# Three seams of a decoder layer: where constants are loaded, how rows enter the FFN, and the order of the last down units

### What does this kernel compute?

```python
def reference(x, ...):
    h = rms_norm(x, attn_pre_g)
    qkv = h @ w_qkv                      # (2048, 6144), split into q, k, v of two groups of 8 heads
    # partial rotary on q and k, then per head:
    oa = moba_attention(qa, ka, va)      # group A: causal at this length
    ob = dilated_mixture(qb, kb, vb)     # group B: three dilated branches
    mix = concatenate([rms_norm(oa, moba_out_g), rms_norm(ob, dil_out_g)])
    x = x + rms_norm(mix @ w_o, attn_post_g)
    h = rms_norm(x, ffn_pre_g)
    y = conv_glu_ffn(h, w_gate, w_up, conv_w, conv_b, w_down)   # (gelu(conv3(h Wg)) * (h Wu)) Wd
    return x + rms_norm(y, ffn_post_g)
```

### What was edited?

Start: two semaphores instead of one for the constants. The identity and the first gain column stay at the head of ScalarE's queue (`s_boot`); the other seven loads (five constants, two gain rows of 1 MB each) move to SyncE's queue, after the 24 weight units of the first quad, and are waited for before the second quad. The first transposes wait for half of x and cover two banks instead of four. The two sine activations and the sign of the sines move into the first quad.

FFN entry: ScalarE casts three units ahead instead of four before the last squares, VectorE reduces the squares before it evacuates the last chunk, one half of that evacuation lies behind the first additions, and two banks are transposed before the first unit.

End: the last four down units are multiplied first for token tile 0, then for token tile 1. PSUM is one tensor, with the banks of a tile side by side, so that two banks are squared or evacuated by one instruction of 1024 columns. Each tile has its own reduction, root, additions and stores, and the stores are shared between two queues.

```diff
+            def load_constants():
+                sp.dma_start(cols[:, KT:2 * KT], ffn_pre_g).then_inc(s_const, 16)
+                sp.dma_start(cols[:, 2 * KT:3 * KT], moba_dil_g).then_inc(s_const, 16)
+                sp.dma_start(conv_c[:, :, :], conv).then_inc(s_const, 16)
+                sp.dma_start(mask_t[:, :, :], score_mask.rearrange("g p k -> p g k")).then_inc(s_const, 16)
+                sp.dma_start(count_t[:, :, :], key_count.rearrange("g p k -> p g k")).then_inc(s_const, 16)
+                sp.dma_start(post_g[:, :], attn_post_g.to_broadcast((P, D))).then_inc(s_gain, 16)
+                sp.dma_start(ffn_g[:, :], ffn_post_g.to_broadcast((P, D))).then_inc(s_gain, 16)
             load_quad(0)
+            load_constants()
             with sp.Fori(1, QUADS - 1) as i:
                 load_quad(i)
...
         def _(act):
-            act.dma_start(ident[:, :], identity).then_inc(s_const, 16)
-            act.dma_start(cols[:, 0:KT], attn_pre_g).then_inc(s_const, 16)
-            act.dma_start(cols[:, KT:2 * KT], ffn_pre_g).then_inc(s_const, 16)
...
-            act.dma_start(ffn_g[:, :], ffn_post_g.to_broadcast((P, D))).then_inc(s_gain, 16)
+            act.dma_start(ident[:, :], identity).then_inc(s_boot, 16)
+            act.dma_start(cols[:, 0:KT], attn_pre_g).then_inc(s_boot, 16)
...
-            act.wait_ge(s_const, 16 * 7)
-            act.wait_ge(s_angle, 1)
-            nc.scalar.activation(rope_sin[:, :], angle[:, :], ACT.Sin).then_inc(s_sin, 1)
-            nc.scalar.activation(rope_cos[:, :], cos_arg[:, :], ACT.Sin).then_inc(s_sin, 1)
+            act.wait_ge(s_boot, 16 * 2)
...
                     if isinstance(i, int) and i == 0:
+                        if n == 3:
+                            act.wait_ge(s_angle, 1)
+                            nc.scalar.activation(rope_sin[:, :], angle[:, :], ACT.Sin).then_inc(s_sin, 1)
+                            nc.scalar.activation(rope_cos[:, :], cos_arg[:, :], ACT.Sin).then_inc(s_sin, 1)
                         continue
...
             quad(0)
+            act.wait_ge(s_const, 16 * 5)
...
-            high_parts_ahead(0, RING)
+            high_parts_ahead(0, RING - 1)
             c = OUT_CHUNKS - 1
             act.wait_ge(s_used, y_done(c))
             for t in range(TT):
...
                     residual_high(n, KT // 2, KT)
+                if n == 1:
+                    high_parts_ahead(RING - 1, RING)
...
+            def down_squares(t, half):
+                b = (t * OUT_CHUNKS + 2 * half) * CHUNK
+                nc.scalar.activation(square_out[:, 2 * t + half, :], psum[:, b:b + UNIT], ACT.Square,
+                                     accum_out=y_sumsq[:, t, half:half + 1]).then_inc(s_d_sq, 1)
+            act.wait_ge(s_first_rows, 1)
+            act.wait_ge(s_up_out, FT)
+            down_squares(0, 0)
+            act.wait_ge(s_d_out, 1)
+            down_squares(0, 1)
             act.wait_ge(s_used, DOWN_DONE)
-            for c in range(OUT_CHUNKS):
-                for t in range(TT):
-                    y_squares(c, t, (4 if c < 2 else 0) + 2 * (c % 2) + t, s_d_sq)
+            down_squares(1, 0)
+            act.wait_ge(s_d_out, 3)
+            down_squares(1, 1)
...
         def _(dve):
-            dve.wait_ge(s_const, 16 * 7)
+            dve.wait_ge(s_boot, 16 * 2)
...
-            for n in range(RING):
+            for n in range(RING - 1):
                 low_part((F_START + n) // RING, n % RING)
             c = OUT_CHUNKS - 1
-            for t in range(TT):
-                take_y(c, t, c * TT + t)
+            dve.wait_ge(s_y_sq, OUT_CHUNKS * TT)
             chain.link(nc.vector.tensor_reduce(sumsq[:, :], y_sumsq[:, :, :], AX_X, ALU.add))
             chain.settle()
             mean_square(D)
+            take_y(c, 0, c * TT)
             dve.wait_ge(s_rms, 4)
...
             add_y(0)
+            take_y(c, 1, c * TT + 1)
             for n in range(F_UNITS):
                 if n < KT // 2:
-                    if n % 2 == 0 and n // 2 + 1 < OUT_CHUNKS:
+                    if n in (2, 4):
...
                         add_y(n // 2 + 1)
                     residual_low(n, KT, KT)
+                    if n == 0:
+                        add_y(1)
+                if n == 1:
+                    low_part((F_START + RING - 1) // RING, (RING - 1) % RING)
...
+            def take_down(t, half):
+                b = (t * OUT_CHUNKS + 2 * half) * CHUNK
+                hs = slice(half * UNIT, (half + 1) * UNIT)
+                nc.vector.tensor_tensor(y_out[:, t, hs], psum[:, b:b + UNIT], ffn_g[:, hs],
+                                        ALU.mult).then_inc(s_d_out, 1)
+            def finish_rows(t):
+                take_down(t, 1)
+                dve.wait_ge(s_d_sq, 2 * t + 1)
+                take_down(t, 0)
+                dve.wait_ge(s_d_sq, 2 * t + 2)
+                chain.link(nc.vector.tensor_reduce(sumsq[:, t:t + 1], y_sumsq[:, t, 0:2], AX_X, ALU.add))
+                chain.settle()
+                nc.vector.tensor_scalar(var[:, t:t + 1], sumsq[:, t:t + 1], 1.0 / D, EPS,
+                                        ALU.mult, ALU.add).then_inc(s_var, 1)
+                dve.wait_ge(s_rms, 6 + t)
+                dve.wait_ge(s_d_out, 2 * t + 2)
+                for c in range(OUT_CHUNKS):
...
+                    nc.vector.scalar_tensor_tensor(out=y_out[:, t, cs], in0=y_out[:, t, cs],
+                                                   scalar=rms_row[:, t:t + 1], in1=resid[:, t, cs],
+                                                   op0=ALU.mult, op1=ALU.add).then_inc(s_res, 1)
+            dve.wait_ge(s_first_rows, 1)
+            finish_rows(0)
+            dve.wait_ge(s_used, DOWN_DONE)
+            finish_rows(1)
...
         def _(pe):
-            pe.wait_ge(s_const, 16 * 7)
+            pe.wait_ge(s_boot, 16 * 2)
...
-            for b in range(4):
-                if b == 0:
-                    for h in range(2):
-                        pe.wait_ge(s_x[h], 16 * TT)
+            pe.wait_ge(s_x[0], 16 * TT)
+            for b in range(2):
                 transpose_residual(b, 0)
...
-            pe.wait_ge(s_y_out, OUT_CHUNKS * TT)
-            for b in range(4):
+            pe.wait_ge(s_y_out, (OUT_CHUNKS - 1) * TT)
+            for b in range(2):
                 transpose_updated(b)
...
+            i = D_ITERS - 1
+            for n in range(RING):
...
+                for t in range(TT):
+                    ins = down_rows_of(n, t, False)
+                ins.then_inc(s_used, 1)
+            for t in range(TT):
+                for n in range(RING, D_UNITS):
+                    if t == 0:
+                        pe.wait_ge(s_a_lo, i * 2 + 2)
+                        pe.wait_ge(s_lo, i * D_UNITS + (D_START + n + 1))
+                    ins = down_rows_of(n, t, False)
+                    if t == 1:
+                        ins.then_inc(s_used, 1)
+                if t == 0:
+                    ins.then_inc(s_first_rows, 1)
```

More of the change, by code:

```diff
@@ L180, in layer_kernel @@
         y_out = place("y_out", [P, TT, D], at=0)
+        square_out = place("square_out", [P, 4, UNIT])
         angle = place("angle", [ROT, SEQ], at=48 * KIB)
@@ L184, in layer_kernel @@
         pos_i = place("pos_i", [ROT, SEQ], I32)
-        bank = [ctx.enter_context(nc.psum_tensor(f"bank{b}", [P, CHUNK], F32)) for b in range(8)]
+        psum = ctx.enter_context(nc.psum_tensor("psum", [P, 8 * CHUNK], F32))
+        bank = [psum[:, b * CHUNK:(b + 1) * CHUNK] for b in range(8)]
         Q_BANK, K_BANK, V_BANK, S_BANK, O_BANK = 0, 2, 4, 6, 7
@@ L192, in layer_kernel @@
         s_x = [sem(f"x_loaded{h}") for h in range(2)]
+        s_boot = sem("boot_consts_loaded")
         s_const = sem("consts_loaded")
@@ L241, in layer_kernel @@
         s_a_lo = sem("a_lo_ready")
+        s_first_rows = sem("first_token_tile_done")
         s_d_sq = sem("down_squared")
@@ L332, in _ @@
                          down_rows[:, bass.ds(i * 4 + n // 2, 1), (n % 2) * UNIT:(n % 2 + 1) * UNIT], 1)
-            for c in range(OUT_CHUNKS):
-                for t in range(TT):
-                    sp.wait_ge(s_res, c * TT + t + 1)
+            for t in range(TT):
+                for c in (0, 2):
+                    sp.wait_ge(s_res, t * OUT_CHUNKS + c + 1)
                     sp.dma_start(out_rows[:, t, c * CHUNK:(c + 1) * CHUNK],
@@ L419, in quad @@
                         if n == 8:
+                            for h in range(2):
+                                act.wait_ge(s_x[h], 16 * TT)
                             residual_sumsq()
@@ L506, in _ @@
                 down(i)
-            act.wait_ge(s_used, DOWN_DONE)
-            for c in range(OUT_CHUNKS):
-                for t in range(TT):
-                    y_squares(c, t, (4 if c < 2 else 0) + 2 * (c % 2) + t, s_d_sq)
+            def down_squares(t, half):
[7 more added lines that the diff above has]
+            down_squares(0, 1)
+            act.wait_ge(s_used, DOWN_DONE)
```

(83 more changed lines are left out.)

### What did one profiled run look like?

How to read it: one execution, slowest core, us unless ns; L and a number is a source line. 1 busy time by engine, 2 the same in 40 slices (tenths; PEclk the granted TensorE clock), 3 DMA queues, 4 the chain that set the end, 5 groups by cost and what they waited for, 6 DMA issues and landing times.

```text
span 1584.8 us, 27901 instructions
## 1 busy us (share of the span) xinstructions
PE 1506.7 (95%) x10336; PEld 1404.3 (89%) x10336; DVE 900.6 (57%) x1285; ACT 650.9 (41%) x780; POOL 182.0 (11%) x172
## 2 busy tenths in 40 slices
PE   5998989998789999999999999999999999999995
PEld 5988888887669999999999999999999888888884
DVE  4555565655456656666655666665566544545454
ACT  4443433444345434344333443443334444444442
POOL 0522324230000001111100111110011000000000
PEclk9999999999899999999999999999999999999998
DMA  8554545454354666666666666656665655655552
GB/s 278 180 166 136 162 136 171 127 171 133 112 170 125 200 185 182 184 183 177 181 186 185 179 180 184 183 175 185 185 185 174 193 189 192 191 190 192 189 193 84
DMA packets 126294, 276.31 MB, mean 174 GB/s; under 512 B 8976, under 2 KB 9776, under 8 KB 126000
## 3 DMA queue, kind: packets, MB, share of 16 engines
q1 hardware_dynamic: 124608, 272.66, 56.2%
q10 hardware_dynamic: 1648, 3.14, 0.5%
HBM read 273.67 MB, written 2.10 MB: 174 GB/s over the span
## 4 chain that ended last, share of the span: by engine, by line
issue 66%; PE 21%; DVE 5%; POOL 4%; ACT 3%; DMA 1%; ACTq 0%; POOLq 0%; DVEq 0%
POOL act_g L555 4%; PE bank L935 3%; PE bank L939 3%; PE bank L937 3%; PE bank L918 3%; PE bank L920 3%; PE bank L922 3%; ACT w_hi L361 2%; DVE w_lo L573 1%; DMA count_t<-in_key_count 1%; DVE probs L649 1%; PE bank L979 1%; ACT exps L383 1%; DVE row_max L640 1%; DVE masked L636 1%
## 5 line engine op out<-in xcount | busy, mean ns | idle before, releaser
L573 DVE TENSOR_TENSOR w_lo<-stage,w_hi 128x1024 fp32r<-128x1024 f32 x512 | 633.3, 1238 | 594.3 <-ACT w_hi L361 593.6
L361 ACT CAST w_hi<-stage 128x1024 fp32r<-128x1024 f32 x512 | 536.5, 1048 | 724.9 <-PE bank L922 423.2
L918 PE MATMUL bank<-hT_lo,w_hi 128*128 128x256 f32 x2560 | 730.7, 285 | 1.0 <-DVE w_lo L573 1.0
L920 PE MATMUL bank<-hT_hi,w_hi 128*128 128x256 f32 x2560 | 725.6, 283 | 0.0
L922 PE MATMUL bank<-hT_hi,w_lo 128*128 128x256 f32 x2560 | 725.4, 283 | 0.0
L918 PEld LDWEIGHTS bank<-hT_lo,w_hi 128*128 128x128 f32 x2560 | 492.7, 192 | 1.6 <-issue 1.2
L920 PEld LDWEIGHTS bank<-hT_hi,w_hi 128*128 128x128 f32 x2560 | 492.7, 192 | 0.4
L922 PEld LDWEIGHTS bank<-hT_hi,w_lo 128*128 128x128 f32 x2560 | 492.5, 192 | 0.0
L1089 PE MATMUL bank<-w_hi,a_hi 128*128 128x512 f32 x512 | 159.5, 393 | 0.0
L1089 PE MATMUL bank<-w_hi,a_lo 128*128 128x512 f32 x512 | 158.3, 390 | 1.0 <-DVE aT L822 1.0
L1089 PE MATMUL bank<-w_lo,a_hi 128*128 128x512 f32 x512 | 158.6, 391 | 0.0
(11 more groups left out here) (99 smaller groups left out, 820.7 us busy)
## 6 DMA issues: line engine op xcount, KB each, us to landing
stage<-in_w_gate SPq DMA_DIRECT2D x128, 512.0 KB, 3.7
stage<-in_w_up SPq DMA_DIRECT2D x128, 512.0 KB, 3.7
stage<-in_w_down SPq DMA_DIRECT2D x128, 512.0 KB, 4.7
stage<-in_w_qkv SPq DMA_DIRECT2D x96, 512.0 KB, 3.7
stage<-in_w_o SPq DMA_DIRECT2D x32, 512.0 KB, 3.8
resid<-in_x SPq DMA_DIRECT2D x4, 512.0 KB, 7.3
out<-y_out SPq DMA_DIRECT2D x8, 256.0 KB, 3.4
post_g<-in_attn_post_g ACTq DMA_DIRECT2D x1, 1024.0 KB, 14.8
```

What stands on the lines that cost most here:

```text
L361: nc.scalar.copy(w_hi[s][:, :], stage[s][:, :]).then_inc(s_hi, 1)
L573: nc.vector.tensor_tensor(w_lo[s][:, :], stage[s][:, :], w_hi[s][:, :].bitcast(F32), ALU.subtract).then_inc(s_lo, 1)
L918: nc.tensor.matmul(o, w_hi[s][:, w], hT_lo[:, k, :], start=(k == 0 and j % 2 == 0), stop=False, skip_group_check=True)
L920: nc.tensor.matmul(o, w_hi[s][:, w], hT_hi[:, k, :], start=False, stop=False, skip_group_check=True)
```

### How long did it take before?

| | |
|---|---|
| time, median of 3 runs | 1587.79 us (1587.0 to 1588.45) |
| span of the profiled execution | 1584.8 us |
| PE (matmul) busy | 1506.7 us, 95% of the span |
| VectorE busy | 900.6 us, 57% |
| ScalarE busy | 650.9 us, 41% |
| GpSimd busy | 182.0 us, 11% |
| bytes read from HBM | 273.67 MB, 174 GB/s over the span |

### What was expected?

The prediction took TensorE, busy for 95% of the span, as the limit between the seams. Savings of 8 us (start), 2.7 us (FFN entry) and 5.2 us (end) summed to 16 us, giving 1572 us, between 1567 and 1578.

### Faster or slower?

About level: a run takes 0.33% less time than it did.

| | before | after |
|---|---|---|
| time, median | 1587.24 us (1586.03 to 1588.45) | 1581.6 us (1580.65 to 1584.4) |
| ratio | | 0.9967, 95% interval 0.9956 to 0.9978 |
| span of the profiled execution | 1584.8 us | 1579.7 us |
| first transpose on TensorE | 18.55 us | 10.95 us |
| end of the last product | 1567.6 us | 1569.8 us |

The account below looks back on a forecast made before the run.

Parts of the forecast that it names:

- The first step: Between the three seams: TensorE, busy for 95% of the span, is the limit, so savings or losses reach the end unchanged.
- Start, forecast 8 us: Kernel start: TensorE waits for identity and first gain column until about 10.5 us, not 18.55 us; about 8 us saved.
- the strongest way to a slower end: Weights' queue between the first two quads: constants landing one after another hold it about 50 us; about 1599 us; slower 0.04.
- the cover that the forecast counted on: Behind the moved constants: eight buffered units at 2.9 us each cover 23 us of a held weights' queue.
- FFN entry, forecast 2.7 us: FFN entry: cast and one evacuation moved behind the addition, fewer transposes ahead; first unit starts some 2.7 us earlier.
- Two banks of transposes instead of four ahead of the first unit: FFN entry: counted among the changes that start the first unit some 2.7 us earlier.
- End, forecast 5.2 us: Behind the last product: first tile's rows complete 5.5 us earlier; tail about 12 us for 17.2, saving 5.2 us.

### Why was the prediction wrong, and where it was right?

The forecast was 1572 us (1567 to 1578): 8 us from the start, 2.7 us from the FFN's entry, 5.2 us from the end. Measured: 1581.6 us, 0.9967 of before (0.9956 to 0.9978), 5.6 us less. By the lead in the traces and the end changed alone, the start gave 0.3 us, the FFN's entry took 2.0 us, and the end gave 7.3 us. Here the lead is how much earlier ScalarE starts the same cast than in the kernel before.

**Main cause.** The first step failed: that TensorE is the limit between the three seams, so that what is saved at one reaches the end unchanged. In the first nine units (a unit is one 512 KB slot of weights) behind each entry it is not. Each of the first eight units needs a bank of transposes by TensorE, then a scaling and a cast on ScalarE and two subtractions on VectorE. The change transposes two banks ahead of the first unit instead of four, so that the cast of unit n stands behind a transpose made after unit n-2. ScalarE then has no units prepared when its two squares of the rows come (3.9 us), and TensorE waits for the low parts of units 7 and 8: 2.2 us, at both entries. Two more banks of transposes (0.9 us) stand in the stream; at the start they stood in a wait that is there anyway.

Two kernels with the banks put back show it. With four banks ahead at both entries (the second additions moved up for it) the kernel takes 1572.17 us, 0.9916 of before (0.9902 to 0.9929); with four at the start alone 1578.67 us, 0.9949 (0.9933 to 0.9966). The traces agree on the size. Between the starts of units 1 and 9, TensorE lost 3.7 to 3.8 us against the kernel before at the start in each of three traces with two banks ahead, and 3.4 us at the FFN's entry in each of three; with four banks ahead it lost nothing, in four traces at either place.

The first unit itself also ran at half rate: 5.1 instead of 2.95 us at the start, 4.3 instead of 3.3 us in the FFN. This is a second part and not the same one: with TensorE kept busy by added products the first unit at the start ran at full rate, and 3.7 us were lost all the same. How much of it the change brought is open. At the start, the kernel with the end alone changed, whose start is the old one, also ran its first unit at half rate (4.7 us). In the FFN this cost 1.0 to 2.3 us against the kernel before in three traces with the entry as changed, and 0.3 to 0.5 us in three with the old entry.

**Start, forecast 8 us.** That the wait for seven constants would shrink to the identity and one gain column at about 10.5 us was right: 10.95 us, 7.6 us earlier. At unit 14 only 0.33 us of it was left: the 8 us of the forecast's sum were 0.3 us. Beside the main cause a detail was missed: before, the table load of ScalarE (1.28 us at 11.0 us) lay in idle time; now one stands before the first scaling, which TensorE waits for (the lead at the first unit was 6.25 us and not 7.6), and one before the sines. The Trainium skill, in "ScalarE: Activation LUTs", section "What ACT_TABLE_LOAD costs", gives about 1283 ns for the load itself; the trace agrees, with 1.28 us.

**Constants in the weights' queue.** Their seven loads, moved behind the first weights, were named as the strongest way to a slower end, with 1599 us. The lead fell by 0.9 us around them, and by 0.1 to 0.8 us in the other traces with this start: the gain rows landed after 8.3 and 10.3 us and not one after another, and unit 24 was cast 5.4 us late, which the prepared units nearly covered. Here the cover that the forecast counted on was real.

**FFN entry, forecast 2.7 us.** The steps to the first unit were right: the first added rows came 2 us sooner and the first unit started 2.2 us sooner. What followed was not seen: the casts lost 2.0 us between the projection's end and the FFN's second round, where 2.7 us were to be gained. With four banks ahead they gain 2.1 us; in that trace the half-clock stretch at the entry is also about half as long, so part of this is the clock.

**"Two banks of transposes instead of four ahead of the first unit" was counted as a gain.** It is the reverse. At the start the first unit is not held by TensorE at all (it waits 3.7 us for the first low part), and with four banks it started at 16.52 us, with two at 16.63. In the FFN two banks start the first unit 0.6 us sooner, counted from the projection's end, and lose 3.4 us within nine units.

**End, forecast 5.2 us.** Right in its mechanism, and too small: 7.3 us, shown by the kernel with the end alone changed, 1580.25 us, 0.9952 (0.9936 to 0.9969). The tail fell from 17.2 to 9.9 us. VectorE was free 0.6 us after the last product (forecast 1.2), the second tile took 6.15 us (forecast 6.5), and the last stores, shared between two queues, were done 3.2 us after the last addition and not 4.3.

**What stays open.** Single traces of kernels with the same middle differ there: the lead at unit 130 against that at unit 28 changed by +0.4 us in the changed kernel, +2.8 us with four banks at the start and -3.0 us with the FFN's entry undone, in code that none of them touches. This goes with the granted clock. Short stretches at a clock of 0.50 lie between these units, three in the kernel before, three (in other places) in the changed kernel, one with four banks at the start and five with the entry undone, and the lead changes by 1.3 to 1.6 us at each that only one of two traces has. Why such a stretch comes in one execution and not in another is open. Together they are as large as one seam, which is why the seams are judged by the casts' lead across them. Whether moving the squares or the table loads alone would have been enough was not tried.

### What carries over to other kernels?

When a change starts the critical engine earlier, look at the stretch right behind the start: count how many units the helpers have ready, and which of their work depends on the critical engine itself. Work of that engine that lies in a wait (here two banks of transposes at the start) is free and buys the helpers a lead; moved behind the wait it costs its own time and the lead. To find where a gain went, follow the same event (the cast of unit n) through both traces: the difference names the seam in a table of a few lines, where busy shares say nothing.

### What did the runs show of the hardware?

The rate of TensorE's first unit at the start differed from trace to trace, and there the profile's clock does not always tell. In the changed kernel, after eight transposes and 3.7 us of waiting, the products of unit 0 started 0.213 us apart; with 5.5 us of added products right before them, 0.12 us apart. These are the two levels, 1.2 and 2.4 GHz, for 256 columns (256/1.2 = 213 ns). The code ahead of the unit does not settle the level: after the same sixteen transposes the products stood 0.12 us apart in the kernel before, and most of them 0.213 us apart in the kernel with the end alone changed, after waits of 0.97 and 0.65 us. In a window with 17 products in either trace, which is half rate, the granted clock reads 1.00 in the changed kernel and 0.50 with four banks ahead at the start (window and its width in us, TensorE's busy time with its count, clock, DMA share, GB/s):

```profile
17.20:20.40 3.20, 3.20 (x17) 1.00 0.65 191
17.20:20.40 3.20, 3.20 (x17) 0.50 0.69 180
```

So at the start of a span the spacing of equal products is the thing to read. The Trainium skill, in "TensorE: Matmul & The Clock Gate", section "Wait — 56ns, not 53.3ns?", gives N columns at 1.2 GHz as the spacing at the low level, which the trace's 213 ns agrees with, and about 2.5 ns above N at 2.4 GHz at the high one, which makes an estimate of 109 ns; these products measured 120 ns.
